# Odd layer of a three-layer block: where the decay columns, the squares, the output gates and two weight tiles stand in the order

### Which function is being tuned?

```python
def odd_layer(x, ...):
    proj = rmsnorm_2(x, norm_g) @ w_in                 # 2048 x 6160
    xc, zc, qd, kd, vd, zd, a_pre, b_pre = split_cols(proj, OD_SIZES)
    ...
    yc = rg_lru(xconv, gate_w, gate_b, lam) * jax.nn.silu(zc)
    qkv = jax.nn.silu(causal_dwconv(jnp.concatenate([qd, kd, vd], axis=-1), conv_d_w))
    q, k, v = jnp.split(qkv, 3, axis=-1)
    q = l2norm(q.reshape(b, s, H_D, HD_D))             # 8 heads of 128
    k = l2norm(k.reshape(b, s, H_D, HD_D))
    beta = jax.nn.sigmoid(b_pre)
    g = -jnp.exp(a_log) * jax.nn.softplus(a_pre + dt_bias)
    od = gated_delta_chunkwise(q, k, v, beta, g)       # inverse of a triangular matrix, then the state
    yd = rmsnorm_2(od, onorm_g).reshape(b, s, W_D) * jax.nn.silu(zd)
    y = jnp.concatenate([yc, yd], axis=-1)
    return y @ w_out
```

### What does the change do?

The output gates leave `delta_rows` and are done in quarters (tanh and product over 128x512 each) in the second half of `delta_core`, behind the values; the norm of heads 0 to 3 goes with them, from the start of that half. The decay columns leave the place six steps behind the decay sums and come behind the 16 query and key blocks. The squares, four heads to a step, with roots and unit scaling, alternate with the 8 value blocks. `beside` ends when the side work ends, and tiles of od_d that remain go into the filling of `delta_core`. `core_keys` is followed by two tiles where it was one, and the last norm by one where it was none. The loads of the staging buffer wait for the last two value blocks, no longer for the gates.

```diff
+def beside(main, side, per):
+    due = 0.0
+    for _ in side:
+        due += 1
+        while due >= per:
+            next(main, None)
+            due -= per
...
-        interleave(products(), side(), OD_PACE)
-        self.add("stage_load", g=0)
-        self.add("stage_load", g=1)
+        first = products()
+        beside(first, side(), OD_PACE)
+        def rest():
+            yield from first
+            self.add("stage_load", g=0)
+            self.add("stage_load", g=1)
+            yield from self.product("od_out_a", "B", range(8), "evac_stage")
         def core():
             yield from self.delta_core()
             self.add("delta_norm", h=4)
+            yield 1
             yield from self.delta_out()
-        fill(core(), self.product("od_out_a", "B", range(8), "evac_stage"))
+        fill(core(), rest())
...
         self.add("delta_decay", u=self.use(3))
-        for _ in range(6):
-            yield
-        self.add("delta_cols", u=self.use(3))
         yield
-        for n0, n1 in ((0, 16), (16, 24)):
-            yield from staggered(range(n0, n1), [turn, conv, squash, None, None, back, keep],
-                                 until=lambda n: self.landed("od_d", n * P, (n + 1) * P))
-            if n0:
-                break
+        def units():
+            self.add("delta_cols", u=self.use(3))
             for tt in range(TT):
-                self.add("delta_squares", tt=tt)
-                yield
+                for h in range(0, 16, 4):
+                    self.add("delta_squares", tt=tt, h=h)
+                    yield
                 self.add("delta_rstd", tt=tt)
                 for h in (0, 8):
                     yield
                     self.add("delta_unit", tt=tt, h=h)
-        while self.landed("od_d", 3072, 4096) is None:
-            yield
-        for tt in range(TT):
-            self.add("delta_gate", tt=tt, t=self.tanh())
-            yield
+        stages = [turn, conv, squash, None, None, back, keep]
+        ready = lambda n: self.landed("od_d", n * P, (n + 1) * P)
+        yield from staggered(range(16), stages, until=ready)
+        unit = units()
+        for _ in staggered(range(16, 24), stages, until=ready):
+            next(unit, None)
+            yield
+        run(unit)

     def delta_core(self):
         for q in range(2):
...
-            if q:
-                self.add("delta_norm", h=0)
             yield 1
...
                 self.add("core_keys", q=q, tt=tt, u=u, u_decay=self.at["decay", tt])
-            yield 1
+            yield 2
...
             self.add("core_values", q=q, u=u)
+            if q:
+                for h in (0, 4):
+                    for tt in range(TT):
+                        self.add("delta_gate", tt=tt, h=h, t=self.tanh())
+                self.add("delta_norm", h=0)
             yield 1
...
     def stage_load(g):
         wait.wait_ge(s["x_stored"], 32)
-        wait.wait_ge(s["silu_made"], order.n_tanh)
+        for n in (22, 23):
+            wait.wait_ge(k.bank_written[2 + n % 2], order.at["delta_back", n] + 1)
```

More of the change, by code:

```diff
@@ L1939, in delta_keep, with delta_squares @@
                        scale=0.5).then_inc(k.bank_read[b], 1)
-    def delta_squares(tt):
+    def delta_squares(tt, h):
         x, junk = k.view(OD_Q, TT, 3072), k.view(OD_T + 1536, P)
@@ L1945, in delta_squares @@
             a.wait_ge(k.bank_read[2 + n % 2], order.at["delta_back", n] + 1)
-        for h in range(16):
+        for h in range(h, h + 4):
             a.wait_ge(s["delta_squared"], 16 * tt + h)
@@ L1954, in delta_rstd, with delta_gate @@
         act.activation(st, st, ACT.Sqrt).then_inc(s["delta_root"], 1)
-    def delta_gate(tt, t):
+    def delta_gate(tt, h, t):
         projected("od_d", 3072, 4096)
-        tanh_half(k.view(OD_T, 1024), k.view(OD_Z, TT, 1040)[:, tt, 0:1024], t)
+        tanh_half(k.view(OD_F + 384, 512), k.view(OD_Z, TT, 1040)[:, tt, h * P:(h + 4) * P], t)
     def core_turn(q, i, b, u):
@@ L2573, in delta_unit, with delta_gate @@
         unit(k.view(OD_Q, TT, 3072), tt, h, "delta_unit")
-    def delta_gate(tt, t):
-        x = k.view(OD_Z, TT, 1040)[:, tt, 0:1024]
-        silu(x, k.view(OD_T, 1024), x, t)
+    def delta_gate(tt, h, t):
+        x = k.view(OD_Z, TT, 1040)[:, tt, h * P:(h + 4) * P]
+        silu(x, k.view(OD_F + 384, 512), x, t)
     def core_turn(q, i, b, u):
```

### Where does the old version spend its time?

The page is one execution under the profiler, slowest core; times in us unless marked ns, Lnnn a source line. Parts: engine busy times, 40 slices in busy tenths (PEclk is TensorE's granted clock), DMA queues, the critical chain, the costliest instruction groups (busy, mean ns, idle before and its releaser), DMA issues.

```text
span 2270.1 us, 28971 instructions
## 1 busy us (share of the span) xinstructions
PE 2173.5 (96%) x11637; PEld 1847.5 (81%) x11637; DVE 1268.1 (56%) x1823; ACT 1106.6 (49%) x1780; POOL 158.8 (7%) x154
## 2 busy tenths in 40 slices
PE   8999989989999999999998999999999999988889
PEld 6788878868888888888887888879988888877877
DVE  5454555565545555555566444655566557766555
ACT  6453445554444444444445445644455556675423
POOL 1001020010000000000001000000002000001231
PEclk9999999989999999999999999999999999999999
DMA  6645545445555555565655655644547645544225
GB/s 226 202 142 156 157 136 185 173 142 189 187 191 191 187 189 192 188 188 191 203 196 176 195 189 182 205 139 150 157 168 240 222 150 149 170 141 147 68 80 195
DMA packets 202470, 393.53 MB, mean 173 GB/s; under 512 B 12753, under 2 KB 51929, under 8 KB 200928
## 3 DMA queue, kind: packets, MB, share of 16 engines
q1 hardware_dynamic: 195072, 361.73, 49.7%
q0 software_dynamic: 7264, 29.95, 3.8%
HBM read 383.17 MB, written 8.45 MB: 173 GB/s over the span
## 4 chain that ended last, share of the span: by engine, by line
PE 87%; DVE 6%; ACT 4%; issue 2%; DMA 1%; POOL 0%; SPq 0%; DVEq 0%; ACTq 0%
PE gemm L1131 26%; PE gemm L1133 26%; PE gemm L1132 25%; PE bank L1114 4%; DVE w_lo L2052 2%; ACT w_hi L1647 1%; PE bank L1209 1%; ACT arena L1948 1%; PE bank L1524 1%; ACT arena L1686 0%; DMA w_raw<-in_ev_w_out 0%; DVE arena L2059 0%; PE bank L1514 0%; PE bank L1236 0%; PE bank L1235 0%
## 5 line engine op out<-in xcount | busy, mean ns | idle before, releaser
L2052 DVE TENSOR_TENSOR w_lo<-w_raw,w_hi 128x1024 fp32r<-128x1024 f32 (+5 forms) x712 | 874.3, 1233 | 724.6 <-ACT w_hi L1647 723.0
L1647 ACT ACTIVATE w_hi<-w_raw 128x1024 fp32r<-128x1024 f32 (+5 forms) x712 | 726.3, 1025 | 656.9 <-PE gemm L1133 612.8
L1131 PE MATMUL gemm<-w_hi,xA_hi 128*128 128x512 f32 (+6 forms) x1952 | 763.9, 391 | 9.7 <-DVE w_lo L2052 9.7
L1133 PE MATMUL gemm<-w_hi,xA_lo 128*128 128x512 f32 (+6 forms) x1952 | 745.3, 382 | 0.0
L1132 PE MATMUL gemm<-w_lo,xA_hi 128*128 128x512 f32 (+6 forms) x1952 | 744.9, 382 | 0.0
L1131 PEld LDWEIGHTS gemm<-w_hi,xA_hi 128*128 128x128 f32 x1952 | 371.9, 191 | 69.8 <-DVE w_lo L2052 11.9
L1133 PEld LDWEIGHTS gemm<-w_hi,xA_lo 128*128 128x128 f32 x1952 | 370.9, 190 | 60.8
L1132 PEld LDWEIGHTS gemm<-w_lo,xA_hi 128*128 128x128 f32 x1952 | 372.2, 191 | 55.8
L1131 PE MATMUL gemm<-w_hi,xB_hi 128*128 128x512 f32 x896 | 355.0, 396 | 0.0
L1133 PE MATMUL gemm<-w_hi,xB_lo 128*128 128x512 f32 x896 | 350.1, 391 | 0.0
L1132 PE MATMUL gemm<-w_lo,xB_hi 128*128 128x512 f32 x896 | 349.5, 390 | 0.0
(11 more groups left out here) (336 smaller groups left out, 1239.0 us busy)
## 6 DMA issues: line engine op xcount, KB each, us to landing
w_raw<-in_w_up SPq DMA_DIRECT2D x128, 512.0 KB, 3.6
w_raw<-in_w_down SPq DMA_DIRECT2D x128, 512.0 KB, 3.7
w_raw<-in_ev_w_in SPq DMA_DIRECT2D x112, 512.0 KB, 3.3
w_raw<-in_w_in SPq DMA_DIRECT2D x64, 512.0 KB, 3.8
w_raw<-in_od_w_in SPq DMA_DIRECT2D x64, 458.0 KB, 3.7
w_raw<-in_w_out SPq DMA_DIRECT2D x32, 512.0 KB, 3.7
w_raw<-in_ev_w_out SPq DMA_DIRECT2D x32, 512.0 KB, 4.2
w_raw<-in_od_w_in SPq DMA_DIRECT2D x32, 512.0 KB, 4.2
```

Source lines behind the costliest of these rows:

```text
L1131: pe.matmul(out, xh, hi, start=(k0 + j == 0), stop=False)
L1133: t = pe.matmul(out, xl, hi, start=False, stop=(k0 + j == nk - 1))
L1647: act.activation(k.w_hi[:, j % SPLIT_SLOTS, 0:GRAN * w], piece, ACT.Copy).then_inc(s["w_hi_made"], 1)
L2052: dve.tensor_tensor(k.w_lo[:, slot, cols], k.raw[:, j % RAW_SLOTS, cols], k.w_hi[:, slot, cols].bitcast(F32), ALU.subtract).then_inc(s["w_ ...
```

### What were the times without the change?

| what | value |
|---|---|
| median of three | 2273.57 us |
| profiled execution | 2271.45 us, span 2270.1 us |
| PE busy | 2173.5 us (96%) |
| DVE busy | 1268.1 us (56%) |
| ACT busy | 1106.6 us (49%) |
| DMA, mean over the span | 173 GB/s |
| chain that ended last | PE 87%, DVE 6%, ACT 4%, issue 2%, DMA 1% |
| one matmul of a weight tile (xA, L1131) | 391 ns, twelve to a tile |
| one split: high part on ACT, low part on DVE | 1025 ns, 1233 ns |

### What happened to the run time?

About level: a run takes 0.47% more time than it did.

The changed kernel took 2284.32 us (median of four, 2281.38 to 2285.61) against 2272.85 us of the kernel before, timed beside it; the ratio is 1.0047, 95% interval 1.0029 to 1.0064. It is slower by about 11 us, where 18 us less had been forecast. The profiled execution took 2285.45 us, its span is 2284.2 us.

A forecast was written before the change was run, and what follows sets the result against it. TensorE was taken as the bound, with only short waits for VectorE and ScalarE to win: 4.6 + 4.5 + 7 + 4 + 1 = 21 us, less 3 us, giving 2255 us, range 2246 to 2266.

The forecast's parts named there:

- The turn of the decay columns waits 4.6 us for the decay sums: Decay columns' turn: its 4.6 us wait for the decay sums should go, since it would come some sixty steps later.
- The first turns of the core wait 4.5 us behind the gates: Start of the core: the 4.5 us wait behind the output gates should go, hidden behind a tile in the second half.
- the 3 us taken off for value rows, gates and norm together: Deduction of 3 us: value rows and squares share ScalarE; gates and norm, about 6 us of it, precede the second state.
- A second tile in front of each half of the inverse: Inverse's first level: a second 4.7 us tile before each half covers nearly all of four waits totalling 7.9 us, say 7.
- Squares spread four at a time win 4 us: Stretch of the 32 squares: spread four at a time, they leave perhaps 2 of 6.2 us TensorE idle time, winning 4.
- The norm off the start of the second half wins 1 us: Start of the core's second half: moving the norm away from there is worth about 1 us.
- Two or three tiles are left in the output turns: Output turns: they had four tiles and give up two; the two or three left are enough for the last norm.
- The road to a slower kernel: Value rows held 14 us, state 9, output turns 6: 29 against 21 to 23 won, about 2280 us; slower chance 0.04.

### Why was the prediction wrong?

The main cause of the slower time: the change took cover away, and the waits that it meant to remove weren't cured, but passed on. Three moves cost 3 to 5 us each, and the fourth, the gates, won nothing.

- Six empty steps, four weight tiles' time, had stood between VectorE's decay sums and the first blocks; they are gone, and with them put back alone the kernel took 2278.3 us instead of 2285.
- Two tiles were taken out of the output turns and put in front of the inverse; with them put back alone it took 2279.9 us. These two moves are 4.9 and 3.4 us by traces aligned at untouched code, of the 9.9 us by which the changed kernel is longer there (the medians say 6.9 and 5.3 of 11).
- The new places of the squares and the decay columns let the blocks reach their column groups just as these land. With the six steps back the stage in front of the core takes 550.8 us, from an untouched line to its end, where it takes 546.9 with the gates moved alone: 3.9 us are lost, and a delay of two steps behind each landing gave 4.3 us back there.
- The gates are neutral as measured: alone in the kernel before they gave 2273.3 against 2275.2 us, 7.3 us won in front of the core and 6.9 lost behind it. In this lies the largest single loss, 7.1 us at the second state; with the gates put into the first half and nothing else changed, the changed kernel took 2276.2 us.

Step by step against the prediction:

- The turn of the decay columns waits 4.6 us for the decay sums and would come sixty steps later, 4.6 us won: this step failed. VectorE works on the decay sums for 7.4 us and does nothing else meanwhile, so whatever needs VectorE next waits, not the columns alone. With the columns moved and the six steps kept, a weight tile waited 4.8 us in their place; with the six steps gone as well, a block turn waited 8.7 us. Instead of winning 4.6 us, the change lost 3.4 there (8.7 against 4.6 and 0.7 for the tile behind it), and more by blocks that, four tiles earlier now, meet their column groups as they land.
- The first turns of the core wait 4.5 us behind the gates: right, that wait went, and with the slow stretch behind it 7.3 us were won there. But the 3 us taken off for value rows, gates and norm together were mis-sized. Gates and norm keep ScalarE for 9.5 us and not 6, since each tanh waits 0.76 us for VectorE's product of the one before, and the norm needs a table load (1.28 us); a split follows. TensorE stood for 4.0 us before the second state and ran slowly for 7, which is 7 us.
- A second tile in front of each half of the inverse covers nearly all of the 7.9 us of its first level, 7 won: this step failed twice. A weight tile was priced at 4.7 us, twelve times the 0.39 us that a matmul takes from start to end; but matmuls overlap, and they start 0.23 us apart, so a tile is 2.8 us. In order of time in the changed kernel:

```profile
2237.41 0.39 PE L1150 MATMUL gemm<-w_hi,xB_hi 128*128 128x512 f32 x1
2237.63 0.39 PE L1151 MATMUL gemm<-w_lo,xB_hi 128*128 128x512 f32 x1
```

And a tile brings its own split, which goes in front of the masks in VectorE's list. The changed kernel, VectorE in order of time, behind the keys of the first half:

```profile
2101.21 1.22 DVE L2071 TENSOR_TENSOR w_lo<-w_raw,w_hi 128x1024 fp32r<-128x1024 f32 x1
2104.21 1.74 DVE L2071 TENSOR_TENSOR w_lo<-w_raw,w_hi 128x1024 fp32r<-128x1024 f32 x1 [1.78 <-ACT w_hi L1666]
2105.88 1.80 DVE L2615 TENSOR_TENSOR arena<-arena,const 64x256 f32<-64x256 f32 x2
2108.53 0.43 DVE L2619 TENSOR_TENSOR arena<-const,arena 128x256 f32<-128x256 f32 x1 [0.85 <-PE bank L1523]
...
2109.21 0.84 DVE L2615 TENSOR_TENSOR arena<-arena,const 64x256 f32<-64x256 f32 x2
```

The second split (2104.21) begins 1.78 us late, because its high part waited for a slot that TensorE frees when the first tile is done; so the mask of the first level (L2615) is ready 2 us after the second tile's end. The waits of the second token half (1.7 and 2.1 us) are a round trip, since their mask (2109.21) stands in VectorE's list behind two operations on the result of the first half; a tile in front of both doesn't cover it. So 0.7 us was won at the first level. The second tile also took away a wait that the prediction didn't name: GpSimd's first masks of the second half stand behind the store and load of a staging buffer, and with one tile TensorE waited 2.7 us for them. In all it won 3.0 us up to the last product of the core (680.3 us from the marker with the tiles back, against 683.0 less 5.7 for the two tiles), and the output turns lost 6.4.
- Squares spread four at a time win 4 us: this step failed. The two waits of 3.4 and 2.8 us went, but without all squares in front of them the value blocks reach the column groups as they land, and two turns wait 3.4 and 3.5 us for the eviction, each with a slow stretch behind it as before. An eviction alone holds a turn for 1.3 us; the other 2 us are what stands before it in ScalarE's list, four squares and a split at the first of the two, three splits at the second, themselves late behind the table load and the root that follow the squares. A delay of two steps behind each landing gave 4.0 us back by aligned traces. The stage in front of the core came out even, +0.4 us, where 13 us were forecast.
- The norm off the start of the second half wins 1 us: right. The decay turns wait 0.2 instead of 1.8 us, and with the norm moved and one tile as before, the core takes 104.7 us from its first decay to its values, against 105.8 in the kernel before.
- Two or three tiles are left in the output turns, enough for the last norm: this step failed. For the norm it was enough; but the fourth turn reuses the second's bank and the third the first's, and with no tile between, they wait 1.8 and 2.5 us for VectorE, with a granted clock of 0.79 over 6 us behind it. That loss of 6.4 us stood in the prediction only as a way to be wrong.
- The road to a slower kernel that the prediction named, 2280 us, had two of its three terms nearly right: 9 us at the state, where 7.1 were lost, and 6 at the output turns, where 6.4 were. Its third, value rows held up by squares for 14 us, was far too large: squares and columns together cost 3.9. Its chance of 0.04 was far too small for four moves that each lean on cover taken from elsewhere.

### What carries over to other kernels?

Ask of a wait which engine is closed, and for how long, before moving the instruction that waits: whatever comes next behind the closed engine inherits the wait, and only work that doesn't need that engine covers it. Price cover by the distance between starts, not by the duration of one matmul, and count the split that each tile brings with it. When a block moves to a new place, add up the whole list of its engine there, with table loads and the ping-pong between two engines, and compare it with what TensorE has to do until the next result of that engine.

### What did the runs show of the hardware?

- Waits of TensorE of a few us are followed by a stretch at a lower granted clock: in the changed kernel 0.57 over 4 us behind the waits of 8.7 and 3.5 us, 0.68 over 4 us behind that of 3.4, 0.57 over 7 us behind that of 4.0; in the kernel before also 0.57 over 4 us (from 2041 us) behind one of 2.8 us. Behind a wait of 1.3 us the clock stayed at 1.00. A stretch of 4 us at 0.57 costs 1.7 us (4 x 0.43), that of 7 us 3 us, so a wait of 3.5 us costs half as much again.

```profile
1987.00:1991.00 4.00, 4.00 (x22) 1.00 0.31 107
...
2062.00:2066.00 4.00, 3.74 (x12) 0.57 0.82 228
```

- The start-to-start distance of matmuls with 512 columns was 0.43 us at the low clock and 0.23 us at full clock. The Trainium skill, page "TensorE: Matmul & The Clock Gate", section "Wait — 56ns, not 53.3ns?", gives 427 ns for the cold and 216 ns for the warm array; the cold value agrees with the trace, the warm one is 0.01 us below it.
- While GpSimd built its masks, the same two multiplications of VectorE (L2615) took 1.80 us instead of 0.84 (2105.88 against 2109.21 above), and 1.82 against 0.84 in the second half. GpSimd's list at the first of these; its next mask starts at 2112.07 us:

```profile
2104.14 4.13 POOL L2896 TENSOR_TENSOR arena<-arena,const 64x256 f32<-64x256 f32 x4
```

  The Trainium skill, page "SBUF — State Buffer", section "Who interferes with whom", has a VectorE instruction with two inputs in SBUF contend with a GpSimd instruction that reads SBUF; the trace agrees for these rows. For the splits it is mixed: that of 2104.21 us took 1.74 us, but that of 2101.21 us took 1.22, though masks of GpSimd from 2101.38 us ran beside it. No run here separates the port from other causes.
- The last matmul of the marker line, in code that no edit touches, started between 1531.9 us (kernel before) and 1536.1 us (changed kernel) in the eight profiled executions of this study. A difference of a few us between two single traces says nothing until they are aligned at such a point.
